# Order of the root-spreading matmuls and of two splits at the entry of the FFN and short-convolution stages

## What was changed

In the short-convolution layer TensorE spreads the root right behind tile `cv0` and ahead of tile `b0`, where it did so behind `b0`; the PSUM order, and with it the banks of `root2` and `b0`, follows. On ScalarE the high half of `l1_1` is made ahead of the two squares that feed the root, where it was made behind them. On VectorE, in both FFNs, the low half of unit `ffn{n}_1` is made behind the low halves of the normed input, where it was made ahead of the residual additions that come before the FFN.

```diff
@@ -526,10 +526,10 @@
         plan_norm(2)
         for j in range(KD):
             O.add(f"cv{j}", "dve")
-            O.add(f"b{j}", "dve")
             if j == 0:
                 O.add("root2", "dve")
-        O.emptied_as("root2", "cv0", "b0")
+            O.add(f"b{j}", "dve")
+        O.emptied_as("root2", "cv0")
@@ -1239,13 +1239,12 @@
                 begin(f"cv{j}")
                 if j == 0:
                     end("cv0", project_pair(bank("cv0"), 2, u, lambda k, m: (3 * k + m) * P))
+                    spread_root(2)
                 else:
                     project(bank(f"cv{j}")[:, 0:T], 2, u, lambda k: 3 * k * P)
                     end(f"cv{j}", project(bank(f"cv{j}")[:, T:2 * T], 2, u, lambda k: (3 * k + 1) * P))
                 begin(f"b{j}")
                 end(f"b{j}", project(bank(f"b{j}")[:, 0:T], 2, u, lambda k: (3 * k + 2) * P))
-                if j == 0:
-                    spread_root(2)
@@ -1728,8 +1727,8 @@
             ffn(0, "out0", "l1_0")
             norm_T_hi(2)
+            split("l1_1")
             square(2, added("ffn0"))
-            split("l1_1")
             for j in range(2, KD):
                 split(f"l1_{j}")
@@ -2020,6 +2019,7 @@
             def ffn(n, after):
                 norm_lo(2 * n + 1)
+                split(f"ffn{n}_1")
                 copy(f"root{2 * n + 1}", ffn_root, T)
@@ -2212,7 +2212,6 @@
             split("ffn0_0")
-            split("ffn0_1")
@@ -2242,7 +2241,6 @@
             split("ffn1_0")
-            split("ffn1_1")
             add_out("out1")
             ffn(1, "fq")
```

## The computation

```python
def _rmsnorm(x, w):
    xf = x.astype(jnp.float32)
    y = xf * lax.rsqrt(jnp.mean(xf * xf, axis=-1, keepdims=True) + EPS)
    return y.astype(x.dtype) * w
...
def _short_conv_layer(x, norm_w, in_w, conv_w, out_w):
    h = _rmsnorm(x, norm_w) @ in_w
    gate_b, gate_c, v = _split(h, (SC_WIDTH, SC_WIDTH, SC_WIDTH))
    y = gate_b * _causal_dwconv(gate_c * v, conv_w)
    return x + y @ out_w

def _swiglu_ffn(x, norm_w, w_gate, w_up, w_down):
    h = _rmsnorm(x, norm_w)
    return x + (jax.nn.silu(h @ w_gate) * (h @ w_up)) @ w_down
...
    for i in range(DEPTH):
        mix_p, ffn_p = layers[i]
        if i % 2 == 0:
            x = _parallel_mixer_layer(x, *mix_p)
        else:
            x = _short_conv_layer(x, *mix_p)
        x = _swiglu_ffn(x, *ffn_p)
    return _rmsnorm(x, final_norm)
```

## Where the time went without the edit

| | |
|---|---|
| time, median of 3 | 1828.24 us |
| lowest, highest | 1827.76, 1829.66 us |
| the profiled execution | 1829.66 us, its span 1827.9 us |
| TensorE matmul busy | 1747.4 us (96%) |
| VectorE busy | 1521.3 us (83%) |
| ScalarE busy | 1219.8 us (67%) |
| GpSimd busy | 127.2 us (7%) |
| chain that ended last | TensorE 60%, DMA 15%, issue 6%, ScalarE 5%, VectorE 4% |

### One profiled run, no edit

One profiled execution on the slowest core, in us unless ns is written; L12 is line 12 of the kernel. 1 busy time (PEld: TensorE's weight loads), 2 busy tenths in 40 slices (PEclk: granted clock), 3 DMA queues, 4 the chain that ended last, 5 costly groups with the idle time before them and its releaser, 6 DMA issues.

```text
span 1827.9 us, 26401 instructions
## 1 busy us (share of the span) xinstructions
PE 1747.4 (96%) x10404; PEld 1524.0 (83%) x10404; DVE 1521.3 (83%) x1285; ACT 1219.8 (67%) x949; POOL 127.2 (7%) x140
## 2 busy tenths in 40 slices
PE   8999999999999999999999999999999999999997
PEld 7977899999899999988877877778777787778775
DVE  5787656679555676677999999999999999999997
ACT  5455444443333345445788888889888898888985
POOL 1255000000000000431000000000000000000000
PEclk9999999999999999999999999999999999999998
DMA  7521345554354555326799999999999999999994
GB/s 284 191 94 70 138 173 190 202 240 161 110 202 172 189 214 198 125 87 250 308 428 427 428 428 428 428 429 428 429 428 428 429 428 429 428 428 428 429 428 171
DMA packets 40645, 544.13 MB, mean 298 GB/s; under 512 B 4624, under 2 KB 4752, under 8 KB 5904
## 3 DMA queue, kind: packets, MB, share of 16 engines
q1 hardware_dynamic: 40592, 543.39, 72.4%
HBM read 542.33 MB, written 1.05 MB: 297 GB/s over the span
## 4 chain that ended last, share of the span: by engine, by line
PE 60%; DMA 15%; issue 6%; ACT 5%; DVE 4%; POOL 0%; DVEq 0%; ACTq 0%; POOLq 0%; SPq 0%
PE psum L1412 18%; DMA ring<-in_w 15%; PE psum L987 12%; PE psum L837 7%; PE psum L997 6%; PE psum L1426 4%; ACT arena_r L1823 3%; PE psum L1441 2%; PE psum L880 2%; DVE ring_r L2340 1%; PE psum L1176 1%; PE psum L897 1%; PE psum L1350 1%; PE psum L1314 1%; PE psum L848 1%
## 5 line engine op out<-in xcount | busy, mean ns | idle before, releaser
L2340 DVE TENSOR_TENSOR ring_r<-ring,arena_r 128x4096 fp32r<-128x4096 f32 x192 | 847.4, 4422 | 15.4 <-ACT arena_r L1823 11.7
L1823 ACT ACTIVATE arena_r<-ring 128x4096 fp32r<-128x4096 f32 x188 | 682.5, 3630 | 63.9 <-DMA ring<-in_w 63.3
L1412 PE MATMUL psum<-arena_r,stream_r 128*128 128x512 f32 x1024 | 410.5, 401 | 11.0 <-DVE stream_r L2429 9.4
L1412 PE MATMUL psum<-ring_r,stream_r 128*128 128x512 f32 x1024 | 402.9, 393 | 0.0
L1412 PEld LDWEIGHTS psum<-arena_r,stream_r 128*128 128x128 f32 x1024 | 194.8, 190 | 55.6 <-DVE ring_r L2340 11.5
L1610 ACT ACTIVATE arena_r<-ring 128x3072 fp32r<-128x3072 f32 x40 | 111.0, 2774 | 187.5 <-DMA ring<-in_ffn 187.5
L1412 PEld LDWEIGHTS psum<-ring_r,stream_r 128*128 128x128 f32 x1024 | 194.7, 190 | 39.0
L987 PE MATMUL psum<-arena_r 128*128 128x256 f32 x672 | 190.2, 283 | 0.0
L987 PE MATMUL psum<-stream_r,ring_r 128*128 128x256 f32 x672 | 190.2, 283 | 0.0
L987 PE MATMUL psum<-stream_r,arena_r 128*128 128x256 f32 x672 | 190.1, 283 | 0.0
L1441 PE MATMUL psum<-arena_r 128*128 128x512 f32 x512 | 161.2, 396 | 11.3 <-DVE arena_r L2488 10.4
(11 more groups left out here) (336 smaller groups left out, 2687.7 us busy)
## 6 DMA issues: line engine op xcount, KB each, us to landing
ring<-in_w SPq DMA_DIRECT2D x192, 2048.0 KB, 12.8
ring<-in_ffn SPq DMA_DIRECT2D x44, 1536.0 KB, 6.4
ring<-in_w_in SPq DMA_DIRECT2D x8, 2048.0 KB, 7.9
ring<-in_in_w SPq DMA_DIRECT2D x7, 2048.0 KB, 12.5
ring<-in_out_w SPq DMA_DIRECT2D x7, 2048.0 KB, 8.1
ring<-in_l_in SPq DMA_DIRECT2D x8, 1536.0 KB, 8.7
ring<-in_proj SPq DMA_DIRECT2D x2, 2048.0 KB, 8.2
ring<-in_misc SPq DMA_DIRECT2D x1, 1632.0 KB, 8.8
```

The lines of the kernel that those rows point to most:

```text
L1412: last = mm(dst, xg[:, k, :], b[:, k * D_EXPERT:(k + 1) * D_EXPERT], start=(k == 0 and b is u_hi), stop=(k == KD - 1 and b is u_lo))
L1823: A(w_hi[u % HI_SLOTS], ring[:, MOE_SLOT[at], :], ACT.Copy).then_inc(m_hi, 1)
L2340: V.tensor_tensor(ring_r[MOE_SLOT[u % NM]][:, :], raw, w_hi[u % HI_SLOTS].bitcast(F32), ALU.subtract).then_inc(m_lo, 1)
```

## Expected

The prediction took TensorE to bound all three places; losses of 0.9 us at the short-convolution entry and 0.45 us at each of two FFN entries summed to 1.8 us, giving 1830.0 us, range 1828.2 to 1832.2 us.

## Timing with the edit

New time over old: 1.0051, so slower.

The changed kernel takes 1838.16 us (median of 6, 1836.23 to 1839.6) against 1828.48 us of the kernel before (median of 6, 1827.68 to 1829.66): 9.7 us more, a ratio of 1.0051 with a 95% interval of 1.0040 to 1.0063. It is slower by more than the 0.2% that the forecast set as its bound. The profiled execution of the changed kernel took 1835.39 us, less than each of the six.

A forecast was written before the change was run, and what follows sets the result against it.

The forecast's parts named there:

- The bound: All three places: TensorE bounds them; an earlier high half returns at most 0.33 us, an earlier root on VectorE nothing.
- The slip of the squares: Short-convolution entry: squares slip 2.66 us behind the split, TensorE stands still 1.3 us and loses 0.9 us.
- The step that failed: Short-convolution entry: rstd, ready at 394.30 us before, was put at about 397.0 us by the squares' 2.66 us slip.
- The FFN term: Each FFN entry: TensorE waits for the moved split, ending at 491.7 against 491.2 us; 0.45 us lost.
- The sum: Whole kernel: 0.9 + 0.45 + 0.45 = 1.8 us lost, passing through to the end, for 1830.0 us.
- The strongest other way: FFN entries: first unit's projection hides nothing, each late split costs 3.37 us, 1835.8 us; slower by over 0.2%: chance 0.06.

## Looking back

### Why the prediction was wrong

**The outcome and its main cause.** The change made the kernel 9.7 us (0.5%) slower; about 1.8 us slower, within 0.2%, had been forecast. The main cause is that the moved splits now run on VectorE at the moment at which GpSimd makes the inverse root. A split subtracts two operands that both lie in SBUF, and while it runs, GpSimd's operation on 128x1 elements, otherwise 0.19 us long, stands until the split ends: 2.32 us in the short-convolution entry, 2.82 us in each FFN entry. TensorE needs the root next and stands still. Where the split of the short-convolution layer was made to wait for the root, GpSimd's operation fell back to 0.19 us and the kernel took 1832.83 us in place of 1838.16. With an added VectorE operation of 3.35 us in the kernel before, GpSimd took 2.82 us where both inputs lay in SBUF and 0.19 us where one lay in PSUM; the times were 1830.94 and 1829.06 us. This bears out the Trainium skill, "SBUF — State Buffer", section "Who interferes with whom": a VectorE instruction with two SBUF inputs contends with a GpSimd instruction that reads SBUF, since its second input comes through a read interface that the two share. The same section calls this contention an exclusive lock. The trace agrees to the length: GpSimd ended 0.05 us after the split.

**The bound.** It was forecast that TensorE bounds all three places, and that an earlier root on VectorE is worth nothing. It held that nothing was gained: the projections behind the root still follow one another without a gap, and no stretch became shorter. It did not hold for what bounds the changed kernel: at all three entries its chain of waits runs over ScalarE and GpSimd. Nor was the root early. Its matmuls started 11.93 us after the transposes that open the short-convolution layer, against 11.40 us before; where the split waited for the root it was 9.93 us, and the layer was still no shorter than before.

**The slip of the squares, 0.9 us.** It was forecast that moving the split ahead of the squares delays the root by 2.66 us and costs TensorE 0.9 us. That term was right: with the split made to wait for the root, so that GpSimd was not held up, the short-convolution layer, from the transposes that open it to those that open FFN 1, was 0.90 us longer than before (96.37 against 95.47 us). TensorE's idle ahead of the root was 1.26 us there, where 1.3 us had been forecast.

**The step that failed: GpSimd's time was taken as fixed.** The root was put at about 397.0 us by adding the slip of the squares to the time at which it was ready before. The two operations of GpSimd between the squares and the root (0.19 and 0.55 us) were carried over as they stood, though the same change put a 3.36 us subtraction beside them. In the short-convolution layer the hold-up adds 2.0 us: 98.37 us for the layer with 24 added matmuls in the idle that kept the clock up, against 96.37 us where the split waited. The sign stood in the trace of the kernel before: in the layer behind FFN 1 the same GpSimd operation took 3.46 us beside a split of 4.43 us and ended 0.05 us after it, while at the entry of FFN 1, with VectorE idle, it took 0.19 us.

**The FFN term was mis-sized for the same reason.** It was forecast that TensorE waits 0.45 us at each FFN entry for the late low half (the rows it was read from give 0.5: the split to end at 491.75, TensorE there at 491.22). That wait is real but hidden: at the entry of FFN 1 TensorE was free at 495.86 and the low half was written at 496.27, 0.4 us later. GpSimd had the root ready only at 496.96. So TensorE stood idle for 1.24 us, and the entry grew by 1.46 us, three times as much as forecast. With the FFN edits alone the kernel took 1831.01 us beside 1828.47.

**The clock was left out.** In the forecast the idle of TensorE in the short-convolution entry was 1.3 us and without further cost. It became 3.25 us, and the granted clock was then 0.50 (1.2 GHz) from 398 to 402 us and 0.76 in the next 4 us. With 24 matmuls put into that idle the clock stayed at 1.00 and the layer was 2.6 us shorter. How much the clock costs varies from one execution to the next: with the short-convolution edits alone the idle was 3.26 us too, but the clock was 0.57 in the first 4 us and 1.00 in the next, and the layer was 4.43 us longer than before, not 5.50. This fits the Trainium skill, "TensorE: Matmul & The Clock Gate", section "What's actually happening": activity releases the throttle and idleness brings it back. At the FFN entries, with 1.24 us of idle, the clock stayed at 1.00.

**The sum.** In the profile the short-convolution layer costs 5.50 us (0.90 order, 2.0 hold-up of GpSimd, 2.6 clock) and the two FFN entries 1.47 and 1.46 us, 8.4 us together. Some 1.3 us of the 9.7 stay unplaced; the interval of the ratio, 7.3 to 11.5 us, includes 8.4. The two groups of edits measured apart give 4.8 us (short convolution) and 2.5 us (FFNs), 7.4 us together. It was forecast that a loss here passes through to the end, which held: the next layer started 6.05 us later (682.60 against 676.55) and the span ended 5.7 us later, in an execution that was 2.5 us ahead at the transposes of the first FFN, so 8.2 us were lost from there to the end.

**The strongest other way.** A slower end had been tied to TensorE waiting out each FFN split in full, at 1835.8 us. The time went past that number, but not in that way: the low halves were ready before the root was, and the largest loss was in the short-convolution layer.

**What was not tried.** Neither the early root nor the new order on ScalarE was run by itself, so it is not shown whether either alone would have cost or gained anything.

### What to carry to other kernels

When an instruction is moved on VectorE, look at what GpSimd does in the new time slot: a long operation with two SBUF inputs held up even a GpSimd operation of 0.19 us until it ended, and this matters where that small operation feeds the path. If such a pair cannot be kept apart by order, a wait that lets the short one go first can be the faster program, as it was here. And price an idle of TensorE of several us twice: once for its length and once for the low clock that may follow it.

### What the runs showed of the hardware

- GpSimd's hold-up is booked as length of its own instruction, not as idle before it: 0.21 us of idle and 2.82 us for 128x1 elements. An operation of that size with such a length is the sign to look for.
- An operand in PSUM, read six times over, made a 128x3072 addition no slower (3.35 us either way) and left GpSimd free.
- An idle of 3.25 us was followed by a granted clock of 0.50 over 4 us, one of 3.26 us in another kernel by 0.57; idles of 1.24 and 1.26 us were followed by 1.00, and so was the idle of 0.38 us that remained behind the 24 added matmuls.
